# Making the keys and queries of prompt attention in pieces, and splitting the output projection's first weights earlier

### What is the reference?

```python
def attend(q, gates):      # 12 heads of 64, in 4 groups of 3 that share a key/value head
    ...
    s_cmp = einsum(q, kv_cmp keys) * scale; p_cmp = masked_softmax(s_cmp, m_cmp)    # compressed blocks
    s_sel = einsum(q, selected keys) * scale; p_sel = masked_softmax(s_sel, m_sel)
    s_win = einsum(q, window keys) * scale;  p_win = masked_softmax(s_win, m_win)
    o = g[..., 0, :] * o_cmp + g[..., 1, :] * o_sel + g[..., 2, :] * o_win
# mixer_b: concatenate([o_nsa, o_mem]) @ w_out      <- the output projection, 1024 x 1024
```

### What does the change do?

The keys and queries of a group are split in five pieces of 512 columns (two of keys, three of queries), one piece before each of five units on ScalarE, and one unit later on VectorE. The first is made before unit 3 for group 0, and 12 units after the first of the group before for the others. The sample columns are split at the start of the attention. Slot 58 of the weights is split in four pieces of 512 columns before units 110 to 113 (ScalarE) and 111 to 114 (VectorE), in the last query tile of the last group. Its place is that of the transposed probabilities, so those of group 3 are kept elsewhere (`pt_late`).

```diff
@@ -1222,6 +1222,9 @@
         def pt_place(att, job, parts=P):
 
             j = att["jobs"][job]
+            if j["late"]:
+                place = att["pt_late"][j["slot"] % 3]
+                return place[:, 0:j["n"] * j["tiles"]].rearrange("p (c x) -> p c x", x=P * j["tiles"])
             at = 1536 * (j["slot"] % 3)
             return att["pt"][:, at:at + j["n"] * j["tiles"]].rearrange("p (c x) -> p c x", x=P * j["tiles"])
 
@@ -1232,7 +1235,7 @@
                 if n < len(items):
                     u = items[n]
                     if u["group"] is not None:
-                        pe.wait_ge(q_lo_ready, u["group"] + 1)
+                        pe.wait_ge(q_lo_ready, GQ * (u["group"] + 1))
                         pe.wait_ge(dup_in[u["group"] % 2], 16 * (u["group"] // 2 + 1))
                     if n >= 4:
                         pe.wait_ge(*after(sm, "exp_done", n - 3))
@@ -1598,7 +1601,7 @@
                             "n": MEM, "mask": None, "gate": None, "job": h, "pos": i, "tiles": NQT,
                             "free_at": max(h - 2, 0)})
                     jobs.append({"due": len(items) - 1, "n": MEM, "tiles": NQT, "slot": h, "e": e, "out": h, "first": True,
-                                 "last": True, "block": None,
+                                 "last": True, "block": None, "late": False,
                                  "v": lambda c, h=h: rows[:, c, 256 + HD * h:256 + HD * h + HD]})
                     outs.append({"due": len(items) - 1, "jobs": len(jobs), "e": e, "cols": SEQ,
                                  "hi": x3(x_hi)[HD * e:HD * e + HD, KA + tt:KA + tt + 1, 0:SEQ],
@@ -2137,7 +2140,7 @@
                     n = P * (i + 1)
                     out = NG + NQT * g + i
                     jobs.append({"due": len(items) + 2, "n": 32, "tiles": GQ, "e": e, "out": out, "first": True, "last": False,
-                                 "block": blocks[g]["event"] + i, "src": ptc[:, i, :],
+                                 "block": blocks[g]["event"] + i, "late": False, "src": ptc[:, i, :],
                                  "v": lambda c, g=g: vc_p[:, HD * g:HD * g + HD]})
                     for br in range(2):
                         older = [x for x, j in enumerate(jobs) if j["block"] is None]
@@ -2151,7 +2154,7 @@
                                           "job": len(jobs), "pos": r, "tiles": GQ,
                                           "free_at": older[-3] + 1 if len(older) >= 3 else 0})
                         jobs.append({"due": len(items) - 1, "n": n, "tiles": GQ, "slot": tile_jobs, "e": e, "out": out,
-                                     "first": False, "last": br == 1, "block": None,
+                                     "first": False, "last": br == 1, "block": None, "late": g == NG - 1,
                                      "v": lambda c, g=g, br=br: v_bank[:, c, br, HD * g:HD * g + HD]})
                         tile_jobs += 1
                         if g + 1 < NG and i == NQT - 1 and br == 0:
@@ -2164,17 +2167,23 @@
         def att_b():
             items, jobs, outs = nsa_att(*mem_att(qm_b, km_b, mkv_b))
             return {"items": items, "jobs": jobs, "outs": outs, "p": region(lnbuf, 0, 5, 512), "pt": region(walt, 0, 3 * 1536),
+                    "pt_late": [region(arena, 0, 1536), region(arena, 1536, 1536), region(walt, 2048, 1536)],
                     "pc": region(arena, 16960, 384), "pc_st": region(arena, 17344, 36), "ptc": ptc}
 
         att_second = att_b()
+        outb_hi = sem("outb_hi")
         k_hi_ready, k_lo_ready, q_hi_ready, kc_hi_ready = (sem(x) for x in ("k_hi_ready", "k_lo_ready", "q_hi_ready", "kc_hi_ready"))
 
         def first_item(g):
             return 16 + 25 * g
 
-        def prep_at(n):
-
-            return next((g for g in range(NG) if n == (2 if g == 0 else first_item(g - 1) + 8)), None)
+        def prep_piece(n):
+
+            for g in range(NG):
+                x = n - (3 if g == 0 else first_item(g - 1) + 12)
+                if 0 <= x < 2 + GQ:
+                    return g, x
+            return None, None
 
         def q_part(g):
             e, pr = g % 2, g // 2
@@ -2190,23 +2199,55 @@
         def other(g):
             return slice(HD * (1 - g % 2), HD * (1 - g % 2) + HD)
 
+        def out_piece(n):
+
+            x = n - first_item(NG - 1) - 19
+            return x if 0 <= x < 4 else None
+
+        OUTB_COLS = slot_n(W_OUTB) // 4
+
         def act_prep(act, n):
+            if n == 1:
+                act_samples(act, 0)
+            x = out_piece(n)
+            if x is not None:
+                cols = slice(OUTB_COLS * x, OUTB_COLS * (x + 1))
+                if x == 0:
+                    act.wait_ge(*after(ub, "summed", next(i for i, j in enumerate(att_second["jobs"]) if j["late"])))
+                    act.wait_ge(raw_in[W_OUTB % 2], loaded(W_OUTB))
+                    act.wait_ge(tile_done, tiles_through(W_OUTB - 2))
+                nc.scalar.activation(w_hi[:, W_OUTB % 2, cols], w_raw[:, W_OUTB % 2, cols], ACT.Copy).then_inc(hi_ready if x == 3 else outb_hi, 1)
             if n == 0:
                 for e in range(2):
                     half = slice(HD * e, HD * e + HD)
                     ins = nc.scalar.activation(strided(kcs[half, e, 0, 0:1], (128, 2), (1, 32)), kc_p[half, :, :], ACT.Copy)
                 ins.then_inc(kc_hi_ready, 1)
-            g = prep_at(n)
+            g, x = prep_piece(n)
             if g is None:
                 return
-            if g == 1:
+            if g == 1 and x == 0:
                 act.wait_ge(*after(ub, "summed", 4))
-            if g >= 2:
+            if g >= 2 and x == 0:
                 act.wait_ge(*after(ub, "scored", first_item(g - 1) + 1))
-            nc.scalar.activation(ks[g % 2][own(g), :, 0, :], k_part(g), ACT.Copy).then_inc(k_hi_ready, 1)
-            nc.scalar.activation(qs[g % 2][own(g), :, :], q_part(g), ACT.Copy).then_inc(q_hi_ready, 1)
+            if x < 2:
+                nc.scalar.activation(ks[g % 2][own(g), x, 0, :], k_part(g)[:, x, :], ACT.Copy).then_inc(k_hi_ready, 1)
+            else:
+                nc.scalar.activation(qs[g % 2][own(g), x - 2, :], q_part(g)[:, x - 2, :], ACT.Copy).then_inc(q_hi_ready, 1)
 
         def dve_prep(dve, n):
+            if n == 2:
+                dve_samples(dve, 0, 2)
+            x = out_piece(n - 1)
+            if x is not None:
+                cols = slice(OUTB_COLS * x, OUTB_COLS * (x + 1))
+                if x < 3:
+                    dve.wait_ge(outb_hi, x + 1)
+                else:
+                    dve.wait_ge(hi_ready, W_OUTB + 1)
+                ins = nc.vector.tensor_tensor(w_lo[:, W_OUTB % 2, cols], w_raw[:, W_OUTB % 2, cols],
+                                              w_hi[:, W_OUTB % 2, cols].bitcast(F32), ALU.subtract)
+                if x == 3:
+                    ins.then_inc(split_ready, 1)
             if n == 0:
                 dve.wait_ge(kc_hi_ready, 1)
                 for e in range(2):
@@ -2220,19 +2261,22 @@
                     ins = nc.vector.tensor_copy(strided(kcs[turned_half, e, 0, 0:1], (128, 2), (1, 64)),
                                                 strided(kcs[half, e, 0, 0:1], (128, 2), (1, 64)))
                 ins.then_inc(kc_ready, 1)
-            g = prep_at(n)
+            g, x = prep_piece(n - 1)
             if g is None:
                 return
-            dve.wait_ge(k_hi_ready, g + 1)
-            nc.vector.tensor_tensor(ks[g % 2][own(g), :, 1, :], k_part(g), ks[g % 2][own(g), :, 0, :].bitcast(F32),
-                                    ALU.subtract).then_inc(k_lo_ready, 1)
-            dve.wait_ge(q_hi_ready, g + 1)
-            nc.vector.tensor_tensor(qs[g % 2][other(g), :, :], q_part(g), qs[g % 2][own(g), :, :].bitcast(F32),
-                                    ALU.subtract).then_inc(q_lo_ready, 1)
+            if x < 2:
+                dve.wait_ge(k_hi_ready, 2 * g + x + 1)
+                nc.vector.tensor_tensor(ks[g % 2][own(g), x, 1, :], k_part(g)[:, x, :], ks[g % 2][own(g), x, 0, :].bitcast(F32),
+                                        ALU.subtract).then_inc(k_lo_ready, 1)
+            else:
+                r = x - 2
+                dve.wait_ge(q_hi_ready, GQ * g + r + 1)
+                nc.vector.tensor_tensor(qs[g % 2][other(g), r, :], q_part(g)[:, r, :], qs[g % 2][own(g), r, :].bitcast(F32),
+                                        ALU.subtract).then_inc(q_lo_ready, 1)
 
         def sp_prep(sp):
             for g in range(NG):
-                sp.wait_ge(k_lo_ready, g + 1)
+                sp.wait_ge(k_lo_ready, 2 * (g + 1))
                 sp.dma_start(ks[g % 2][other(g), :, :, :].bitcast(F32), ks[g % 2][own(g), :, :, :].bitcast(F32)).then_inc(dup_in[g % 2], 16)
 
         slc_rows = w["cache_slc_kv"].rearrange("n (a s) c h d -> (n a) (s c h d)", s=8)
@@ -2522,8 +2566,6 @@
             meet(act, 4)
             act_att(act, att_second, ub, act_prep)
```

(4 more changed lines are left out.)

### What did one profiled run look like?

The page is one execution under the profiler, slowest core; times in us unless marked ns, Lnnn a source line. Parts: engine busy times, 40 slices in busy tenths (PEclk is TensorE's granted clock), DMA queues, the critical chain, the costliest instruction groups (busy, mean ns, idle before and its releaser), DMA issues.

```text
span 1972.2 us, 30496 instructions
## 1 busy us (share of the span) xinstructions
PE 1779.4 (90%) x12264; PEld 1525.8 (77%) x12264; DVE 757.1 (38%) x1435; ACT 666.0 (34%) x1237; POOL 457.8 (23%) x517
## 2 busy tenths in 40 slices
PE   2999897779899999998999899877788899999997
PEld 2555797449899999998999655544447899999996
DVE  2233413513732223226212388445443733223225
ACT  2223323222532123214223456345453443123222
POOL 0000013524610011225113110233232731001124
PEclk9999998689999999999999899689899999999998
DMA  8231231701223222322322755200002223322321
GB/s 264 92 152 43 72 111 43 246 32 65 85 86 86 85 86 85 86 85 72 113 69 68 203 200 193 54 11 12 11 1 64 65 86 86 87 84 85 90 81 46
DMA packets 147969, 176.91 MB, mean 90 GB/s; under 512 B 6220, under 2 KB 139480, under 8 KB 144888
## 3 DMA queue, kind: packets, MB, share of 16 engines
q1 hardware_dynamic: 138568, 113.24, 19.6%
q0 software_dynamic: 9296, 62.21, 8.9%
HBM read 166.61 MB, written 15.05 MB: 92 GB/s over the span
## 4 chain that ended last, share of the span: by engine, by line
PE 80%; DVE 10%; ACT 3%; issue 3%; SPq 2%; POOL 1%; DMA 1%; DVEq 0%; ACTq 0%; POOLq 0%; PEldq 0%
PE ps L329 41%; PE ps L310 11%; PE ps L1287 4%; PE ps L490 4%; PE ps L970 3%; PE ps L974 3%; PE ps L1250 2%; DVE resid L607 2%; PE ps L1270 2%; PE ps L2396 1%; PE ps L2348 1%; DVE arena L954 1%; SPq L889 1%; DVE rstd L456 1%; DVE x_lo L612 1%
## 5 line engine op out<-in xcount | busy, mean ns | idle before, releaser
L329 PE MATMUL ps<-x_hi,w_hi 128*128 128x272 f32 x1248 | 361.3, 290 | 12.2 <-DVEq L245 6.7
L329 PE MATMUL ps<-x_hi,w_lo 128*128 128x272 f32 x1248 | 360.2, 289 | 0.0
L329 PE MATMUL ps<-x_lo,w_hi 128*128 128x272 f32 x1248 | 359.7, 288 | 0.0
L295 DVE TENSOR_TENSOR w_lo<-w_raw,w_hi 128x2048 fp32r<-128x2048 f32 (+1 forms) x94 | 217.0, 2309 | 208.2 <-ACT w_hi L290 208.0
L329 PE MATMUL ps<-h_lo,w_hi 128*128 128x272 f32 x896 | 258.1, 288 | 0.0
L329 PE MATMUL ps<-h_hi,w_hi 128*128 128x272 f32 x896 | 257.9, 288 | 0.0
L329 PE MATMUL ps<-h_hi,w_lo 128*128 128x272 f32 x896 | 257.3, 287 | 0.0
L329 PEld LDWEIGHTS ps<-x_hi,w_hi 128*128 128x128 f32 x1248 | 236.5, 190 | 14.0 <-DVEq L245 7.4
L329 PEld LDWEIGHTS ps<-x_lo,w_hi 128*128 128x128 f32 x1248 | 236.7, 190 | 0.0
L329 PEld LDWEIGHTS ps<-x_hi,w_lo 128*128 128x128 f32 x1248 | 236.6, 190 | 0.0
L290 ACT ACTIVATE w_hi<-w_raw 128x2048 fp32r<-128x2048 f32 (+1 forms) x94 | 177.7, 1891 | 162.2 <-PE ps L329 159.2
(11 more groups left out here) (399 smaller groups left out, 3343.0 us busy)
## 6 DMA issues: line engine op xcount, KB each, us to landing
w_raw<-in_w_up SPq DMA_DIRECT2D x32, 1024.0 KB, 5.4
w_raw<-in_w_down SPq DMA_DIRECT2D x32, 1024.0 KB, 5.6
out_win_s<-in_cache_win_kv SPq DMA_DIRECT2D x8, 1016.0 KB, 14.9
w_raw<-in_w_in_a SPq DMA_DIRECT2D x7, 1024.0 KB, 5.3
w_raw<-in_w_kv_shared SPq DMA_DIRECT2D x6, 1024.0 KB, 5.2
arena<-in_cache_win_kv POOLq DMA_DIRECT2D x5, 1024.0 KB, 10.0
w_raw<-in_w_mem_kv SPq DMA_DIRECT2D x4, 1024.0 KB, 6.0
w_raw<-in_w_out_a SPq DMA_DIRECT2D x4, 1024.0 KB, 5.1
```

The source lines that it names most:

```text
L295: nc.vector.tensor_tensor(w_lo[:, par, 0:n], w_raw[:, par, 0:n], w_hi[:, par, 0:n].bitcast(F32), ALU.subtract).then_inc(split_ready, 1)
L329: mm = nc.tensor.matmul(ps[:, bank + half, 0:HALF], lhsT, rhs, start=k == 0 and x == 0, stop=k == nk - 1 and x == 2)
```

### How long did it take before?

| what | value |
|---|---|
| time, median of 3 runs | 1969.06 us (1968.24 to 1971.31) |
| the profiled execution's own time | 1973.96 us |
| its span in the profile | 1972.2 us |
| granted TensorE clock, mean of the span | 0.954 |
| PE busy | 1779.4 us (90%) |
| DVE / ACT / POOL busy | 757.1 / 666.0 / 457.8 us |
| PE share of the chain that ended last | 80% |
| DVE / ACT share of that chain | 10% / 3% |

### What happened to the run time?

Run time went down by 1.2%.

The changed kernel takes 1946.74 us (median of 4 runs, 1943.95 to 1949.85) against 1970.18 us before (median of 4). The ratio is 0.9881 with a 95% interval of 0.986 to 0.9902: faster by 23.4 us. In a later comparison the same kernel took 1946.47 us against 1969.32 us (ratio 0.9874, 0.9837 to 0.991). The profiled execution took 1949.85 us, its span is 1948.1 us and its mean granted clock 0.959.

What follows compares the result with a forecast made beforehand. TensorE was taken as bound by the pipeline through the other engines. Gains of 11.3 + 3 + 4 + 2 - 1 = 19.3 us gave about 1950 us, range 1943.5 to 1957.5 us.

Steps and rivals of the forecast that it cites:

- What made the stalls: Attention: TensorE stands still up to 6.2 us when VectorE and ScalarE split a whole group, delaying reciprocals and GpSimd's scaling.
- The price of a whole split: Groups 1 to 3: stretch with a split 52.73 us, without 47.45 us, so 5.3 us per split, 15.8 us for three.
- the gain of 11.3 us that was taken for groups 1 to 3: Attention, groups 1 to 3: whole splits' 15.8 us less 1.5 us per group still lost to pieces.
- 1.5 us for the five pieces of a group: Key and query pieces, each near 0.65 us long, were to lose 0.3 us apiece, 1.5 us per group.
- 3 us for group 0: Group 0: 3 us gained of its 4.7 us stall, as sample columns come in and the pipeline is filling.
- 4 us of pause: Before the projection: with slot 58 and samples already split, it starts right behind the last attention output, gaining 4 us.
- 1 us for the four weight pieces: Last tile of the attention: the four pieces of the weight slot were to cost about 1 us.
- 2 us of clock: Projection's first 4.5 us: full clock instead of 0.50 after a shorter standstill, giving back some 2 us.
- The other side: Each piece delays its unit by its whole length on both engines, 31 us, ending about 1973 us; slower given 0.02.

### Why was the prediction right, and where a step of it was wrong?

The forecast was 1950 us (1943.5 to 1957.5) and the measured time is 1946.74 us, against 1970.18 us before: direction, size and range held. The main cause of the gain is not the one that the forecast named. It is that VectorE now splits one unit behind ScalarE: this alone, with whole splits, took the kernel before from 1969.32 to 1955.68 us, 13.6 of the 22.9 us that the whole change gave in the same comparison.

**What made the stalls.** It was said that TensorE stands still because VectorE and ScalarE stop to split a whole group, and so that cutting the split into pieces takes the stall away. The stall was real (TensorE idle 6.05 us at group 3, waiting for GpSimd's scaling, which waited for VectorE's reciprocal), but its main cause is another. VectorE stood at the same unit as ScalarE and waited for the high part before it gave out its own reciprocal and maximum. The timeline of the kernel before shows it (start, length, instruction, idle before it and what ended it):

```profile
1404.97 0.43 DVE L1392 CUSTOM_DVE_ANT_0 ps<-ps,cst 128x256 f32<-128x256 f32 x1 [3.33 <-PE ps L1250]
1405.32 0.14 DVE L1392 DVE_READ_ACCUMULATOR2_ANT stat<- 128x1 f32 x1
...
1406.59 1.05 ACT L2206 ACTIVATE ks<-arena 64x1024 fp32r<-64x1024 f32 x1
...
1407.67 1.22 DVE L2227 TENSOR_TENSOR ks<-arena,ks 64x1024 fp32r<-64x1024 f32 x1 [2.22 <-ACT ks L2206]
...
1410.83 0.16 DVE L1366 RECIPROCAL stat<-stat 128x1 f32<-128x1 f32 x1
...
1411.10 0.45 POOL L1418 TENSOR_SCALAR lnbuf<-lnbuf,stat,arena 128x128 f32<-128x128 f32 x1 [8.76 <-DVE stat L1366]
...
1411.67 0.45 PE L1270 MATMUL ps<-cst,lnbuf 128*128 128x128 f32 x1 [6.05 <-POOL lnbuf L1418]
```

Between the maximum at 1405 us and the next reciprocal at 1410.83 us there are 2.22 us of waiting and 3 us of splitting. The change moved VectorE's part one unit behind ScalarE's, a `n - 1` in `dve_prep` that the prediction didn't price. With this one line in the kernel before, VectorE stood idle for 2.4 us in front of its four splits instead of 8.6 us, and the longest wait of TensorE for GpSimd's scaling in groups 1 to 3 fell from 6.2 to 2.0 us, though the splits were as long as ever. The time of 1955.68 us has a ratio of 0.9932 (0.9914 to 0.9951), and the way from the attention's start to the projection became 14.5 us shorter (250.2 to 235.7 us), of the 23.8 us that the whole change takes from it. The changed kernel without the lag for keys and queries took 1966.34 us, 3 us under the kernel before, which is no more than the early weight split gave alone (1964.38 us). So small pieces without the lag gave nothing, and the lag between the engines is the main cause of the measured outcome. It is not all of it: from the first block unit to the second the same splits varied by 3 us between executions, and in the two steadier stretches behind it the lag alone gave 5.8 us (105.6 to 99.8 us) and the pieces at their later place a further 6.3 us (to 93.5 us), but only on top of the lag (106.9 us without it).

That the number came out is in part luck. The same sum would have given 1950 us for the kernel with pieces and no lag, which took 1966.34 us and lies outside the range: what the forecast put down to the pieces was mostly the work of a line that it hadn't weighed.

The other parts of the 23.8 us are the early weight split and samples, 3.0 us (a pause shorter by 4.0 us, less 1.0 us for the pieces of the weights), and 6.3 us from the small pieces and their later place, all of it in those two stretches (from the attention's start to its last block unit 170.4 us with the lag alone, 164.0 us in the changed kernel). How the 6.3 us divide is open. With the lag and the early weight split the way to the projection took 232.9 us with whole splits at the old place, 234.0 us with pieces at the old place, 234.4 us with whole splits at the new place and 226.4 us with pieces at the new place. These are one profiled execution each, the extra time of the pieces at the old place is in the unsteady stretch (51.6 us, at a clock of 0.80), and the medians of the four kernels (1949.88, 1945.56, 1949.81 and 1946.74 us) do not tell them apart.

In the Trainium skill, "Trainium Architecture — The Big Picture", section "What this means for kernel authors", it says that the engines are independent and that one holds up another only where a semaphore ties them. The traces agree: VectorE's 8.6 us of idle time were all waits for ScalarE's high parts, and with the same instructions and the same waits, one of them reached a unit later, they shrank to 2.4 us.

**The price of a whole split.** The stretch without a split (47.45 us) was subtracted from one with a split (52.73 us), 5.3 us for each of three. Measured from block unit to block unit, the stretches with the splits for groups 2 and 3 took 52.06 and 53.51 us before and 45.2 and 45.8 us with the pieces of these groups cut to 16 columns, so the whole splits had cost at least 6.9 and 7.8 us. The stretch used for comparison was not clean: it began at 1412.12 us, right behind the third stall, and carried the slow clock that the stall left. Busy time of the kernel before from there:

```profile
1411.67:1416.00 4.33, 4.33 (x9) 1.74 (x10) 1.30 (x6) 1.21 (x6) 1.10 (x2) 0.50 0.14 30
1416.00:1420.00 4.00, 4.00 (x16) 2.36 (x15) 1.72 (x11) 2.24 (x8) 1.66 (x3) 0.63 0.00 0
```

So the gain of 11.3 us that was taken for groups 1 to 3 was too small a term: the three stretches from the first block unit to the fourth became 54.0 - 47.7 + 52.1 - 46.5 + 53.5 - 47.0 = 18.4 us shorter, and 17.0 us in the second profiled execution of the changed kernel.

**The other terms held in size.** 1.5 us for the five pieces of a group: 1.3 us measured with the pieces cut short, with the lag in place. 3 us for group 0: the way from the attention's start to the first block unit went from 25.3 to 22.9 us, 2.4 us. But here too it is the lag and not the pieces: with whole splits and the lag alone it took 22.5 us, with pieces and no lag 25.5 us. 4 us of pause: 5.16 to 1.18 us, 4.0 us. 1 us for the four weight pieces: from the last block unit to the end of TensorE's work for the attention it is 60.2 us without them and 61.2 us with them. 2 us of clock: 19 matmuls took 4.47 us at a clock of 0.50, and 36 took 4.58 us at 1.00; the 17 more are worth 17 x 4.58 / 36 = 2.2 us. In the Trainium skill, "Advanced Engine Details and Errata", section "Clock Domains", the array's clock is said to be gated to 1.2 GHz when it is idle; the trace agrees, with 0.50 behind the pause of 5.16 us, and shows 1.00 behind that of 1.18 us.

The measured terms add up to more than the median gained: 18.4 + 2.4 + 4.0 - 1.0 + 2.2 = 26.0 us, against 23.4 us. In the two profiled executions, whose spans differ by 24.1 us, 2.7 us of it went ahead of the change: the attention began at 1249.5 us before and at 1252.2 us after.

**The other side.** It was feared that each piece delays its unit by its whole length on both engines in turn, 1.3 us per piece, which would end at 1973 us. For keys and queries that is close to what the pieces do without the lag: VectorE waited 24.0 us before 20 pieces, 1.2 us each, and from the attention's start to its last block unit it took 186.4 us against 184.8 us before. The weight pieces kept their lag and their gain, so the kernel took 1966.34 us and not 1973 us. With the lag each piece cost 0.26 us by its length.

### What carries over to other kernels?

Where a pair of engines works in two steps on one thing (high part, low part) inside a pipeline that ties the same two engines to each other by other waits, put the second step at least one unit behind the first, before cutting the work up: here one line gave more than the cutting. A wait that ends on GpSimd may start two engines earlier; follow the releaser's own idle time back before naming the cause. When one stretch is subtracted from another, look at the clock in both, and take none that begins right behind a stall. When a change has several parts, price each line that moves an instruction, the small ones too.

### What did the runs show of the hardware that was not expected?

TensorE's clock fell also behind short pauses that lie close together. In the kernel before with VectorE's splits one unit later and nothing else changed, pauses of 1.04 and 1.99 us with little work between them were followed by half clock (busy time by stretch):

```profile
1345.10:1348.40 3.30, 2.26 (x7) 0.77 (x8) 2.49 (x3) 3.16 (x6) 0.00 (x0) 1.00 0.00 0
1348.40:1350.92 2.52, 0.54 (x3) 0.36 (x4) 2.26 (x9) 0.87 (x4) 1.10 (x3) 0.87 0.99 208
1350.92:1355.00 4.08, 4.08 (x13) 2.47 (x13) 1.17 (x8) 1.99 (x8) 1.65 (x3) 0.50 0.01 2
```

The two pauses are those that end at 1348.40 and 1350.92 us; TensorE was busy for 0.54 us between them, and then worked without a break at 0.50. So a stall that had shrunk from 6 us to 2 us was still followed by half clock. The stretches with the splits for groups 2 and 3 had a mean clock of 0.90 and 0.93 in this kernel, 0.93 and 0.90 with pieces at the old place, and 0.96 and 1.00 only with pieces at the new place.
